# A hybrid decoder block on eight cores: the MLP's second pair of rows moved in the queue, and the prefix's weights in another order

## The edit

In the MLP: SP issues the second pair's load ahead of the seven down-weight pieces. ACT squares this pair after ten tiles of the first group, not before its first tile, and POOL takes its roots before its 14th tile, not before the first. PE transposes the next group's two blocks after 20 and 25 tiles, not after 10 and 16, in every group that has a next one.

In the prefix: POOL issues the window queries after the load of p = 7, not of p = 8, and the retention keys after p = 11, not p = 9. SP issues the constants and the two blocks of rows after v piece 6, not ahead of piece 4. ACT squares these rows at blocks 26 and 27, and DVE scales them after blocks 30 and 31.

```diff
@@ act_prefix
-            if i == 20 or i == 24:
-                act_squares(act, -1 if i == 20 else 0)
+            if i == 26 or i == 27:
+                act_squares(act, i - 27)
@@ dve_prefix
-            if i == 28 or i == 30:
-                if i == 28:
+            if i >= 30:
+                if i == 30:
                     dve.wait_ge(ld_c1, 16 * 5)
-                dve_rows(dve, -1 if i == 28 else 0)
+                dve_rows(dve, i - 31)
@@ pool_prefix
-            if p == 8:
+            if p == 7:
...
-            if p == 9:
+            if p == 11:
                 weights(ld_kr, KR, KR + 512)
@@ sp_prefix
-            if k == 4:
+            sp.dma_start(out=wvf[k % 2][:], in_=w_in_d[k * 128:(k + 1) * 128, VR:VR + 1024]).then_inc(ld_wv[k % 2], 16)
+            if k == 6:
...
-            sp.dma_start(out=wvf[k % 2][:], in_=w_in_d[k * 128:(k + 1) * 128, VR:VR + 1024]).then_inc(ld_wv[k % 2], 16)
@@ sp_second
         sp.wait_ge(pe_ys, 4 * NG)
+        for i in range(2):
+            sp.wait_ge(st_x1[i], 32)
+        sp_pair(sp, 1)
+
         sp.wait_ge(st_wdn, 16 * 8)
         for j in range(7):
...
-        for i in range(2):
-            sp.wait_ge(st_x1[i], 32)
-        sp_pair(sp, 1)
@@ pe_third
-            up(g, 0, 10)
+            up(g, 0, 20)
             if g + 1 < NG:
                 pe_prep(pe, 2 * g + 2)
-            up(g, 10, 16)
+            up(g, 20, 25)
             if g + 1 < NG:
                 pe_prep(pe, 2 * g + 3)
-            up(g, 16, 32)
+            up(g, 25, 32)
             down(g)
@@ act_third
-        act_row_squares(act, 1)
         for g in range(NG):
-            up(g)
+            up(g, 0, 10)
+            if g == 0:
+                act_row_squares(act, 1)
+            up(g, 10, 32)
@@ pool_third
-        pool_row_root(pool, 2)
-        pool_row_root(pool, 3)
         for g in range(NG):
             for ft in range(32):
+                if g == 0 and ft == 13:
+                    pool_row_root(pool, 2)
+                    pool_row_root(pool, 3)
```

More of the change, by code:

```diff
@@ L1470, in act_third, with up @@
         act.wait_ge(ve_t1, 4 * NG)
-        def up(g):
-            for ft in range(32):
+        def up(g, f0, f1):
+            for ft in range(f0, f1):
                 n = 32 * g + ft
```

## The computation

```python
h = rmsnorm(x, pre_mix_norm)
q_r, k_r, v_r, g_r, q_s, k_s, v_s, gate_r, gate_s = split(h @ w_in)
ret = silu(g_r) * retention_chunkwise(q_r, k_r, v_r)   # state over the whole sequence, group-normed
swa = swa_gqa_sinks(q_s, k_s, v_s, sinks)
merged = sigmoid(gate_r) * (ret @ w_ret_out) + sigmoid(gate_s) * (swa @ w_swa_out)
x = x + rmsnorm(merged @ w_out, post_mix_norm)
h = rmsnorm(x, pre_mlp_norm)
u = square(relu(h @ w_up))
x = x + rmsnorm(u @ w_down, post_mlp_norm)
```

## Baseline

| what | value |
|---|---|
| median of 3 runs | 2257.65 us (2257.54 to 2275.16) |
| the profiled execution | 2257.95 us, of which span 2256.1 us on the slowest core (core 3) |
| spans of the 8 cores | 2243.2 to 2256.1 us |
| PE busy | 2169.7 us, 96% of the span |
| DVE, ACT, POOL busy | 871.0, 841.2, 704.2 us |
| PE's long waits | `xb` in the prefix 22.2 us, `rr` in the MLP 18.5 us, the constant `nsink` at the start 13.5 us, `sgr` at the second stage's start 7.4 us |
| moved by transfers | 188.38 MB |

### One profiled run, no edit

How to read it: one execution, slowest core, us unless ns; L and a number is a source line. 1 busy time by engine, 2 the same in 40 slices (tenths; PEclk the granted TensorE clock), 3 DMA queues, 4 the chain that set the end, 5 groups by cost and what they waited for, 6 DMA issues and landing times.

```text
span 2256.1 us, 53728 instructions; the slowest of 8 cores (2243.2 to 2256.1 us)
## 1 busy us (share of the span) xinstructions
PE 2169.7 (96%) x18872; PEld 1545.2 (68%) x18872; DVE 871.0 (39%) x1639; ACT 841.2 (37%) x1965; POOL 704.2 (31%) x1168
## 2 busy tenths in 40 slices
PE   6699999999999979999999969999999999999998
PEld 3346777777777757778877756666666666666665
DVE  4575667776677633333333331111111111111110
ACT  4345556666666522222222222333333333333322
POOL 2213111111111112222222234444444444444442
PEclk9899999999999979999999989999999999999999
DMA  9957511111111154566555560111111111111000
GB/s 158 165 105 125 121 65 65 65 59 61 58 62 65 46 146 118 158 164 161 140 143 150 137 249 32 38 39 39 38 38 38 39 38 39 38 38 39 20 20 19
DMA packets 80290, 188.38 MB, mean 83 GB/s; under 512 B 8736, under 2 KB 21152, under 8 KB 79008
## 3 DMA queue, kind: packets, MB, share of 16 engines
q1 hardware_dynamic: 55328, 143.53, 18.3%
q0 software_dynamic: 24128, 40.38, 12.5%
q10 hardware_dynamic: 576, 1.05, 0.2%
HBM read 170.77 MB, written 62.91 MB: 104 GB/s over the span
## 4 chain that ended last, share of the span: by engine, by line
PE 92%; DMA 4%; issue 1%; DVE 1%; POOL 1%; SPq 1%; ACT 0%; DVEq 0%; POOLq 0%; ACTq 0%
PE bank L1438 20%; PE bank L1455 20%; PE bank L1139 17%; PE bank L533 10%; PE bank L527 8%; PE bank L1180 5%; PE bank L337 2%; PE bank L327 2%; PE bank L511 2%; DMA xb<-xprev 2%; PE bank L666 1%; PE bank L634 1%; DMA cx<-out 1%; PE bank L640 1%; PE bank L677 1%
## 5 line engine op out<-in xcount | busy, mean ns | idle before, releaser
L1438 PE MATMUL bank<-cxT,wup 128*128 128x256 bf16 x4096 | 456.2, 273 | 18.5 <-ACT rr L1478 18.5
L1438 PEld LDWEIGHTS bank<-cxT,wup 128*128 128x128 bf16 x4096 | 399.7, 98 | 68.9 <-issue 18.7
L1455 PE MATMUL bank<-wdn,uT 128*128 128x512 bf16 x2048 | 444.6, 379 | 0.0
L1549 POOL TENSOR_TENSOR uT<-rr 128x256 bf16<-128x256 f32 x512 | 350.3, 692 | 95.8 <-ACT rr L1478 91.5
L1455 PEld LDWEIGHTS bank<-wdn,uT 128*128 128x128 bf16 x2048 | 200.4, 98 | 238.2
L1507 DVE SCALAR_TENSOR_TENSOR ctmp<-bank,dss,gpml 128x512 f32<-128x512 f32 x64 | 45.1, 747 | 658.0 <-POOL dss L1539 658.0
L1478 ACT ACTIVATE rr<-bank 128x256 f32<-128x256 f32 x512 | 196.0, 383 | 260.1 <-PE bank L1438 191.3
L533 PE MATMUL bank<-winA,xT 128*128 128x512 bf16 (+1 forms) x1288 | 258.3, 348 | 0.0
L1139 PE MATMUL bank<-xTg,wg 128*128 128x256 bf16 x2048 | 235.9, 274 | 1.8 <-DVE retT L983 1.8
L1139 PEld LDWEIGHTS bank<-xTg,wg 128*128 128x128 bf16 x2048 | 201.4, 98 | 29.4 <-issue 2.0
L527 PE MATMUL bank<-xT,winA 128*128 128x128 bf16 x3336 | 207.6, 219 | 2.0 <-ACT xT L775 1.3
(11 more groups left out here) (124 smaller groups left out, 2509.0 us busy)
## 6 DMA issues: line engine op xcount, KB each, us to landing
xin<-x SPq DMA_DIRECT2D x32, 512.0 KB, 4.8
xres<-x SPq DMA_DIRECT2D x32, 512.0 KB, 5.8
out<-xres SPq DMA_DIRECT2D x32, 512.0 KB, 4.4
cx<-out SPq DMA_DIRECT2D x16, 1024.0 KB, 5.1
out<-cx SPq DMA_DIRECT2D x32, 512.0 KB, 2.6
xb<-xprev POOLq DMA_DIRECT2D x16, 512.0 KB, 11.5
xT_s<-xT SPq DMA_DIRECT2D x32, 256.0 KB, 4.0
retT_s<-retT SPq DMA_DIRECT2D x32, 256.0 KB, 2.1
```

The costliest lines, as they stand in the source:

```text
L1438: ins = pe.matmul(bank[n % 3][:, 0:256], lhsT=wup[:, k, ft * 128:(ft + 1) * 128], rhs=cxT[g % 2][:, k, :], start=(k == 0), stop=(k == 7))
L1455: ins = pe.matmul(bank[4 + 2 * cc + ct][:], lhsT=uT[:, ff, cc * 128:(cc + 1) * 128], rhs=wdn[:, ff, ct * 512:(ct + 1) * 512], start=(ff == ...
L1549: pool.tensor_tensor(out=uT[:, ft, :], in0=rr[n % 2][:], in1=rr[n % 2][:], op=ALU.mult).then_inc(po_u, 1)
```

## Timing with the edit

The edit saved 0.6% of the run time.

The changed kernel takes 2244.6 us in the median, the kernel before, beside it, 2257.6: a ratio of 0.994, 95% interval 0.9924 to 0.9956. That is 13.0 us less (9.9 to 17.2 by the interval), inside the range given, within 1%, and 6.1 above the 2238.5 forecast. The profiled execution took 2243.65 us; its slowest core is core 1 with a span of 2241.8.

A forecast was written before the change was run, and what follows sets the result against it. The prediction took PE's waits, 22.2 us in the prefix and 18.5 in the MLP, with the lower clock behind them, as what could be gained. Gains of 9.1 (MLP) and 10.0 (prefix) gave 2238.5 us, range 2228 to 2248.

The forecast's parts named there:

- The MLP's first group: First up product: issuing the second pair's load earlier halves PE's 18.5 us idling to 9, a gain of 9.1 us.
- The new wait: MLP's first group: PE idles about 9 us at its transposes after 20 tiles, as DVE still waits for the stores.
- The transposes of the later groups: Fourteen later MLP groups: moving transposes from tiles 10 and 16 to 20 and 25 costs nothing, with 0.67 us of cover.
- Slower: Rival, later MLP groups: POOL's backlog holds the tenth evacuation, each us beyond the cover costing 14 us; chance 0.03.
- The prefix: Blocks before the first stage: 21.4 us lost falls to 11.4, a gain of 10.0 us.
- p9: Prefix, pair 9 (from 0) of the 512 KB loads into `xb`: its 15.26 us stall goes.
- p12: Prefix, pair 12 (from 0) of the `xb` loads: a 7.5 us stall forms here, plus 1.5 for the lower clock.
- DVE's tail: End of the prefix: DVE's second row scaling stands ahead of the last eight evacuations, costing 0.9 us.
- p12 in time: Rival, prefix: q0 keeps its undisturbed rate, so the 7.5 and 1.5 us go; 2229.5 us, chance 0.22.
- The MLP wait goes whole: Rival, MLP's first group: stores land by 1340, 20 us gained instead of 9.1; 2227.6 us, chance 0.06.
- Stall whole: Rival, prefix: the stall moves without shrinking, 15.3 us and the clock, another 7.8 lost; 2246.3 us, chance 0.15.
- MLP unchanged: Rival, MLP's first group: the wait does not shrink, the stores landing 9 us later; 2247.6 us, chance 0.06.

The follow-up runs named there:

- x2: The changed kernel without DVE's two waits for the second stage's last stores at the MLP's start; ratio 0.9916, 2233.7 us.
- x1: The changed kernel with PE's transposes at tiles 10 and 16 again in the 14 later groups; ratio 0.9924, 2235.5 us.
- e8: The changed kernel with the later groups' transposes after the 9th and 25th up product; 2237.25 us, one run.
- x4: The changed kernel with the eight key-weight pieces issued after pair 13, not after pair 11; ratio 0.9941.
- e6: The changed kernel with constants and first two rows issued behind the last v piece; prefix 147.1 us; the same edit, timed in another run, ratio 0.9951.
- e10: The changed kernel itself, unedited, run again for a second trace; 2241.2 us, ratio 0.9953.
- e7: The changed kernel with keys after pair 13 and constants and first two rows behind the last v piece; prefix 156.1 us, no whole-kernel time given.

## Looking back

### Why the prediction was right, and where it was wrong

**The MLP's first group: right.** Predicted gain 9.1; on core 3 the time from first up to first down product went from 48.81 to 39.76, 9.05 (the median of the cores 10.7). The new wait stands where it was put, behind the same stores, and x2, which takes the wait for the stores away, shows that they were its cause. It measured 7.0 on core 1 against 9; the two waits of 0.4 ahead of it, costed at nothing under that cover, and 2.2 us of lower clock after it (40 products in 6.73 us for 4.53; granted 0.55 in 1339.3 to 1344.3) against 1.5 make up for that. What the load's new place, ACT's and POOL's and PE's each bring was not tested one by one.

**The transposes of the later groups: the step that failed.** The prediction costed them at nothing, with the words "the cover is 0.67 us: PE's 13th tile needs ACT's tenth evacuation". The rule holds (a tile needs the evacuation three tiles back), but the row at 1409.49 is the ninth evacuation of its group, counted from the first at 1401.24, not the tenth. It is wanted by the 12th tile, at 1400.06 + 11 x 0.873 = 1409.66, and it ends at 1409.87: without the transposes PE is 0.21 us short, and not 0.67 ahead. In the changed kernel PE also takes 0.14 us from the end of that evacuation to its 12th tile (1389.90 to 1390.04), which makes 0.35 in the second group. Measured: 0.41 in most groups, 5.7 in all, given back by x1 and e8 (rest 883.7). It was the mechanism of the rival *Slower*, with its POOL backlog, one tile earlier than it said, at a price it had put below the cover. These 5.7 are about the 6.1 between forecast and result, but the other terms are known only to some us, as the paragraph on the sizes shows.

**The prefix: the sum right, in part by luck, its cause half right.** The stall did move from p9 to p12 and shrink. On core 3, which the prediction read, the prefix went from 167.5 to 157.5, the 10.0 predicted, and p12 with its clock cost 9.3 where 9.0 was put; over the cores it cost 5.5 to 9.3. The working holds a slip: 112 + 0.4 / 0.155 is 114.6 and not 115.5, so its own rates make the stall 6.6 and not 7.5. Of the 11.4 us predicted as still lost, core 1 shows 0.94 at p10 (0.5 put), 4.23 + 2.81 at p12 with its clock (7.5 + 1.5), none at p8 (1.0) and none in DVE's tail (0.9): the last 32 outer products take PE 7.21 us to the row behind them (152.49 to 159.70), and took 7.22 before. Together 8.0. So terms that were put too high and a yardstick that was the highest of its eight made up for each other.

The rate of q0 in the crowd held roughly (0.064 taken; 1.09 MB in 14 us, 0.078), but its load did not: the prediction let the key weights move in the crowd from 95 on, while they were issued at 84.30, into 14 us in which q1 moved only 0.35 MB. x4 shows the stall without them ahead of p12; e6 shows it gone with the constants and rows elsewhere. It is these 2.3 MB that make p12 late.

Why q1 takes two bytes for each of q0's shows in the packets. While both queues have work all the time, each gets as many packets as the other: in 106 to 112 on core 1 of the change 238 and 238, with 0.82 MB in q1's and 0.45 in q0's; in 82 to 94 on core 3 of the kernel before 575 and 579, with 2.09 and 0.73; and on all cores of both within 3%. A rule of the Trainium skill says the same, if the profile's packets are its packets: by the page "DMA: Bandwidth & Descriptors", section "Queues, rings and completion order", each DMA engine takes turns between the queues by the packet. The trace agrees by these counts. Windows in which one queue has no work yet, or no more, show other counts: x4's 631 to 418 holds 5 us before q0's first packet.

**The sizes do not add on one core.** The gain of 10.0 was worked out on the core with the longest stall of its trace. By the first traces of both kernels the change gains 10.2 in the prefix and 10.7 in the first group and loses 5.6 in the rest, 15.3; by the second traces 8.5 + 9.5 - 5.6 = 12.4. Measured were 13.0 and, in e10, 10.4: medians of the cores come to some 2 us more than the slowest core shows. The forecast gain of 19.1 is missed by 6.1 in the one measurement and by 8.7 in the other, so the later groups' 5.7 are not all of it.

**The rivals.** *p12 in time* is what e6 makes of it, by an edit that the change doesn't have. The rule of the Trainium skill that speaks for that rival (2.0 us plus bytes at 436 GB/s, page "DMA: Bandwidth & Descriptors", section "Anatomy of one DMA — SWDGE (gpsimd) path") gives an estimate of 4.4 us for the two loads by the bfloat16 bytes written, and of 6.8 by the float32 bytes read, which are twice as many. In e6, with the constants out of the way, they took 8.2 to 9.6, longer than either; in e7, with the keys behind them too, 6.2 to 9.2, near the second; beside the constants, as here, 15.2 to 17.5. *The MLP wait goes whole* is x2. *Stall whole* and *MLP unchanged* have nothing for them in the traces.

### What to carry to other kernels

Before moving work that looks free out of a pipelined loop, count by index which evacuation the next tile waits for, and check by the number of products merged in PE's rows; a pause of 0.4 us is worth 0.4 times the trips of the loop. When a late load shares a queue with something, look also at what the other queue asks for in the same microseconds: here moving the 2.3 MB on SP's queue by one piece freed the load, and moving the 1 MB in its own queue did next to nothing. And read a stall on all cores before a gain is worked out from it: 9.9 to 15.3 us were the same stall.

### What the runs showed of the hardware that was not expected

After the prefix the first products run at a lower clock on some cores and not on others. On both cores shown PE had idled 0.26 us ahead of the second transposes and 1.32 ahead of the first product. Windows of core 1 and of core 0 in the changed kernel (stretch, length, busy times of PE, PEld, DVE, ACT and POOL, granted clock, DMA share, GB/s):

```profile
161.00:167.00 6.00, 4.68 (x56) 4.54 (x53) 0.49 (x2) 3.10 (x5) 0.78 (x2) 0.72 0.12 44
```

```profile
160.00:166.00 6.00, 5.87 (x105) 5.89 (x106) 1.18 (x3) 2.32 (x4) 0.78 (x2) 1.00 0.13 46
```

In 164 to 166 the granted clock of core 1 was 0.50, that is 1.2 of 2.4 GHz. Cores 1, 3 and 6 took 29.62 us from the last outer products to the first product of the next stage, the others 28.02. In the second trace of the same kernel (e10) it is cores 0 to 3 that took 29.62; before, it was cores 2 and 4, and in the second trace of before none. So it changes from execution to execution of one program: 1.6 us that a core has or hasn't.
